# RWKV scan: in-place decayed states on TensorE, a predicated copy, one running sum per direction, and a new order of pieces

### What is the reference?

```python
def step(S, inp):
    r_t, w_t, k_t, v_t, a_t, b_t = inp
    sa = jnp.einsum("bhvk,bhk->bhv", S, a_t)
    S = S * w_t[:, :, None, :] + sa[..., :, None] * b_t[..., None, :] + v_t[..., :, None] * k_t[..., None, :]
    return S, jnp.einsum("bhvk,bhk->bhv", S, r_t)
...
kk = kk / jnp.maximum(jnp.sqrt(jnp.sum(kk * kk, axis=-1, keepdims=True)), 1e-12)
k_dir = heads(k[None] * (1.0 + (iclr - 1.0) * k_a))
o_f, s_f = _wkv7_scan(r_h, decay_h[0], k_dir[0], v_h, -kk, kk * iclr_h[0], s0_f, False)
o_b, s_b = _wkv7_scan(r_h, decay_h[1], k_dir[1], v_h, -kk, kk * iclr_h[1], s0_b, True)
```

### What does the change do?

- The running sum of the log decays is one scan for each direction, the backward one over reversed tokens. The two exclusive sums and their exponential go: the negated key is multiplied with the decay of the neighbouring token, and GpSimd writes the chunk's first token (`first_tokens`).
- The chunk-end decays are copied by GpSimd (`ends`) into a table by step, not by VectorE.
- The state is added into PSUM by a product with the identity on TensorE, in front of W. GpSimd's decayed copies (`Sd`) go, and VectorE updates all states of a step in one multiplication.
- The across product Y is copied out of PSUM unmasked, by ScalarE (it was multiplied with a mask by VectorE), and the level's result is put into F by a predicated copy under that mask (it was added).
- The sum of the scaled keys (`kr`) is a piece of its own, and ORDER is new. Key rate (`b0`) and scaled key (`b`, `k`, `kd`) stay on VectorE.

```diff
--- before.py
+++ after.py
@@ -1816,13 +1816,13 @@
     ident, heads, center, heads2, eye2, chunk = (T_(n) for n in ("ident", "heads", "center", "heads2", "eye2", "chunk"))
     between = T_("between").rearrange("p (l n) -> p l n", l=LEVELS)
     chosen = T_("chosen").rearrange("p (l n) -> p l n", l=LEVELS)
+    between_bits = T_("between").bitcast(mybir.dt.uint32).rearrange("p (l n) -> p l n", l=LEVELS)
     mk = tab[:, TAB["mk_f"][0]:TAB["mk_b"][1]].rearrange("p (d q n) -> p d q n", d=2, q=2)
     HEADS = (slice(0, 64), slice(64, 128))
     at_chunk = lambda c: slice(c * C, (c + 1) * C)
     CHUNK = [0, 1, 6, 7, 8, 2, 3, 4, 5, 9]
     PLACE = [CHUNK.index(c) for c in range(NC)]
     crossed = lambda c: PLACE[c] // 5
-    unit = lambda d, c: d * NC + c
     RING, WU, SS, WIDE = 2, 4, 5, 6
     U_AT = 4 * C
     MAIN, CHAIN, POST, PREP = 0, -1, -2, 1
@@ -1830,31 +1830,32 @@
     CHAINS = [("s", 0, list(range(CS)), 0, 0), ("s", 1, list(range(CS - 1, -1, -1)), 0, 1),
               ("p", 0, list(range(CS, NC)), 1, 2), ("p", 1, list(range(NC - 1, CS - 1, -1)), 5, 2)]
     STEPS = [[(s, d, n - at, cs[n - at], q) for s, d, cs, at, q in CHAINS if 0 <= n - at < len(cs)] for n in range(CS)]
+    END_AT = [next(n + 1 for n, chains in enumerate(STEPS) if ("p", d, 1) in [x[0:3] for x in chains]) for d in range(2)]
     has_state = lambda s, m: not (s == "p" and m == 0)
     has_next = lambda s, m: not (s == "s" and m == CS - 1)
     step_of = {(d, c): (n, s, m, q) for n, chains in enumerate(STEPS) for s, d, m, c, q in chains}
 
-    ORDER = [("center*", 1), ("sums", 1), ("sb", 1, 0), ("sums*", 1), ("lora", 1, 0, 0), ("W*", 1, 0), ("sb*", 1, 1), ("U", 1, 0), ("std", 1),
...
+    ORDER = [("kd", 2, 1), ("ka", 2, 1), ("exps", 2, 1), ("U", 2, 6), ("Y*", 2, 4), ("T", 2, 4), ("ar", 2, 1), ("S", 2, 6), ("kr", 2, 1),
...
     OF = {}
-    for base, names in ((MAIN, "sb sb* sk sk* V V* tb tb* tk tk* C F0 CT CT* T T* Y Y* Z Z* M1 Q"), (CHAIN, "W W* U U* S S* Sd O O* fin fin*"),
-                        (POST, "center center* out"), (PREP, "keys lora lora* scan exps b0 ka kd tilde ar bonus_in bonus bonus*"),
+    for base, names in ((MAIN, "sb sb* sk sk* V V* tb tb* tk tk* C F0 CT CT* T T* Y Y* Z Z* M1 Q"), (CHAIN, "W W* U U* S S* O O* fin fin*"),
+                        (POST, "center center* out"), (PREP, "keys lora lora* scan exps end edge b0 ka kd kr tilde ar bonus_in bonus bonus*"),
                         (None, "sums sums* std rstd wider spread spread*")):
         for n in names.split():
             OF[n] = base
@@ -1873,7 +1874,7 @@
             elif 0 <= s + base < KE or (name in ("fin", "fin*") and s + base == -1):
                 yield (name, s + base, *at)
 
-    SLOTS = range(-2, KE + 5)
+    SLOTS = range(-3, KE + 9)
     ring, wide_before = {}, {}
     jobs, wide_last = [], None
     for e in SLOTS:
@@ -1894,7 +1895,7 @@
         kk, kr = sb("e_kk", [P, T]), sb("e_kr", [P, T])
         bon = [sb(f"e_bon{b}", [P, T]) for b in range(3)]
         ab = [sb(f"e_ab{b}", [P, 2, 2, T]) for b in range(3)]
-        pcd = [sb(f"e_pcd{b}", [P, 2 * NC]) for b in range(3)]
+        pcd = [sb(f"e_pcd{b}", [P, CS - 1, 3]) for b in range(3)]
         omka = sb("e_omka", [P, KE])
         o, oc, osq = sb("e_o", [P, T]), sb("e_oc", [P, T]), sb("e_osq", [P, T])
         t20 = sb("e_sums", [P, 2, NC])
@@ -1906,14 +1907,14 @@
         CT, M1, M2T, Y = (sb(f"e_{n}", [P, NC, C]) for n in ("CT", "M1", "M2T", "Yi"))
         Q = [sb(f"e_Q{b}", [P, 2, NC, C]) for b in range(2)]
         W_sb, U_sb = sb("e_W", [P, 3, C]), sb("e_U", [P, CS, 3, C])
-        S_at, Sd = sb("e_S", [P, CS, 3, C]), sb("e_Sd", [P, 3, C])
-        Sfin, stn, st0 = sb("e_Sfin", [P, 2, C]), sb("e_stn", [P, 2, C]), sb("e_st0", [P, 2, C])
+        S_at = sb("e_S", [P, CS, 3, C])
+        stn, st0 = sb("e_stn", [P, 2, C]), sb("e_st0", [P, 2, C])
         s_l = {n: st.enter_context(nc.semaphore(f"scan_loaded_{n}")) for n in ("r", "k", "v", "z", "w2", "a2", "st")}
         s_y = st.enter_context(nc.semaphore("scan_y_stored"))
         s_n = st.enter_context(nc.semaphore("scan_state_stored"))
         pe_, ac_, dv_, po_ = (Steps(nc, st, f"scan_{n}", M) for n in ("pe", "act", "dve", "pool"))
         wide = ps[:, WIDE:WIDE + 2, :].rearrange("p b n -> p (b n)")
-        TAKER = {"sb": dv_, "sk": dv_, "V": ac_, "tb": ac_, "tk": ac_, "CT": ac_, "T": dv_, "Y": dv_, "Z": dv_, "O": ac_,
+        TAKER = {"sb": dv_, "sk": dv_, "V": ac_, "tb": ac_, "tk": ac_, "CT": ac_, "T": dv_, "Y": ac_, "Z": dv_, "O": ac_,
                  "center": ac_, "lora": ac_, "sums": dv_, "spread": dv_, "bonus": dv_}
 
         def waiter(eng):
@@ -1935,6 +1936,7 @@
                     if name in do:
                         do[name](*at)
 
+        chunks = lambda x: x.rearrange("p (c t) -> p c t", t=C)
         spread_over = lambda m, n: m.rearrange("p (o n) -> p o n", o=1).to_broadcast([P, n, m.shape[1]])
         grouped = lambda a: a.rearrange("p (g c) n -> p g c n", g=2)
         over_groups = lambda m: m.rearrange("p (o c n) -> p o c n", o=1, c=1).to_broadcast([P, 2, 5, C])
@@ -2016,19 +2018,29 @@
             def _(po):
                 wait = waiter(po)
 
-                def decayed(i, n):
-
-                    for s, d, m, c, q in STEPS[n]:
-                        if not (has_state(s, m) and has_next(s, m)):
-                            continue
-                        if n:
-                            wait(dv_, "S", i, n - 1)
-                        else:
-                            wait(ac_, "S0", i)
-                            wait(dv_, "end", i, 1)
-                        u = unit(d, c)
-                        po_.did(nc.gpsimd.tensor_scalar(Sd[:, q, :], S_at[:, n, q, :], pcd[i % 3][:, u:u + 1], None, MUL), ("Sd", i, n))
-                walk({"Sd": decayed})
+                def ends(j, d):
+
+                    wait(ac_, "exp", j, d)
+                    if j >= 3:
+                        wait(dv_, "S", j - 3, CS - 2)
+                    e1 = chunks(ab[j % 3][:, 1, d, :])
+                    pc = pcd[j % 3]
+                    if d == 0:
+                        po_.did(nc.gpsimd.tensor_copy(pc[:, :, 0], e1[:, 0:CS - 1, C - 1]))
+                        po_.did(nc.gpsimd.tensor_copy(pc[:, 1:3, 2], e1[:, CS:NC, C - 1]), ("end", j, d))
+                    else:
+                        po_.did(nc.gpsimd.tensor_copy(pc[:, :, 1], e1[:, CS - 1:0:-1, 0]))
+                        po_.did(nc.gpsimd.tensor_copy(pc[:, 5:7, 2], e1[:, NC - 1:CS - 1:-1, 0]), ("end", j, d))
+
+                def first_tokens(j):
+
+                    wait(dv_, "took", "spread", j - PREP, 1)
+                    if j >= 3:
+                        wait(pe_, "O", j - 3)
+                    for d, at in enumerate((0, C - 1)):
+                        po_.did(nc.gpsimd.tensor_scalar(chunks(ab[j % 3][:, 0, d, :])[:, :, at], chunks(kk[:, :])[:, :, at], -1.0, None, MUL), ("edge", j))
+
+                walk({"end": ends, "edge": first_tokens})
 
             @block.tensor
             def _(pe):
@@ -2056,6 +2068,7 @@
                         for d in (0, 1) if part == 2 else (part,):
                             wait(dv_, "b" if name == "sb" else "k", i, d)
                             wait(dv_, "ar", i, d)
+                            wait(po_, "edge", i)
                         bank = pair_free(name, i, part)
                         for n in range(2 if part == 2 else 4):
                             for g in range(2):
@@ -2104,7 +2117,7 @@
 
                 def joined(i, lv):
                     wait(dv_, "took", "T", i, lv)
-                    wait(dv_, "took", "Y", i, lv)
+                    wait(ac_, "took", "Y", i, lv)
                     pe_.did(product(pair_free("Z", i, lv), lambda p: M2T[:, p, :], lambda p: Y[:, p, :]), ("Z", i, lv))
 
                 def from_values(i, n):
@@ -2125,6 +2138,9 @@
                         wait(dv_, "S", i, n - 1)
                     rest = [x for x in STEPS[n] if has_state(*x[0:3:2])]
                     for s, d, m, c, q in rest:
+                        if has_next(s, m):
+                            tiles(ps[:, SS, at_chunk(q)], eye2, S_at[:, n, q, :], 0, q == 0, False)
+                    for s, d, m, c, q in rest:
                         last = tiles(ps[:, WU, at_chunk(q)], ab[i % 3][:, 0, d, at_chunk(c)], S_at[:, n, q, :], crossed(c), False, q == rest[-1][4])
                     pe_.did(last, ("W", i, n))
 
@@ -2139,11 +2155,9 @@
                         wait(ac_, "S0", i)
                         for d in range(2):
                             wait(ac_, "took", "tk", i, d)
-                    opened = True
                     for s, d, m, c, q in STEPS[n]:
                         if has_next(s, m):
-                            tiles(ps[:, SS, at_chunk(q)], Kt[i % 2][:, d, PLACE[c], :], V[i % 2][:, PLACE[c], :], crossed(c), opened, False)
-                            opened = False
```

(79 more changed lines are left out.)

### Where does the old version spend its time?

One profiled execution on the slowest core, in us unless ns is written; L12 is line 12 of the kernel. 1 busy time (PEld: TensorE's weight loads), 2 busy tenths in 40 slices (PEclk: granted clock), 3 DMA queues, 4 the chain that ended last, 5 costly groups with the idle time before them and its releaser, 6 DMA issues. The chain is left out here.

```text
span 2824.4 us, 72603 instructions
## 1 busy us (share of the span) xinstructions
PE 2554.6 (90%) x33002; PEld 1738.7 (62%) x33002; DVE 1799.1 (64%) x2772; ACT 658.0 (23%) x1202; POOL 442.8 (16%) x548
## 2 busy tenths in 40 slices
PE   6999999989999689999999994788888889988699
PEld 2777777634454343467777773677777777777443
DVE  4656565578999802355544445889998989897101
ACT  3101000112111102210000114445545544552100
POOL 2444444300000001000000000112211211111100
PEclk8999999989999899999999996899999999999699
DMA  5232323511322065323233221011111111110351
GB/s 208 81 109 92 103 94 106 200 45 47 103 75 66 10 229 192 112 88 119 99 121 121 99 81 59 20 42 32 46 36 37 38 40 42 31 45 17 111 196 52
DMA packets 180393, 243.12 MB, mean 86 GB/s; under 512 B 22472, under 2 KB 127256, under 8 KB 178933
## 3 DMA queue, kind: packets, MB, share of 16 engines
q1 hardware_dynamic: 167890, 194.97, 21.4%
q0 software_dynamic: 11552, 43.27, 3.8%
q10 hardware_dynamic: 644, 0.24, 0.0%
HBM read 184.95 MB, written 53.49 MB: 84 GB/s over the span
## 5 line engine op out<-in xcount | busy, mean ns | idle before, releaser
L2030 POOL TENSOR_SCALAR e_Sd<-e_S,e_pcd 128x64 f32<-128x64 f32 x256 | 165.4, 662 | 773.8 <-DVE e_S L108 310.9
L105 PE MATMUL ps<-hT_sum,hS 128*128 128x320 f32 x768 | 217.1, 433 | 0.0
L105 PEld LDWEIGHTS ps<-hT_sum,hS 128*128 128x128 f32 x768 | 143.8, 190 | 55.6
L105 PE MATMUL ps<-m_w,m_y 128*128 128x320 f32 (+1 forms) x496 | 166.4, 491 | 0.0
L105 PE MATMUL ps<-hT,hw 128*128 128x320 f32 x512 | 150.9, 439 | 9.0 <-DVE hT L113 9.0
L105 PE MATMUL ps<-f_w,f_y 128*128 128x512 f32 x320 | 141.1, 604 | 10.5 <-DMA f_y<-scratch_y_d 9.7
L105 PEld LDWEIGHTS ps<-m_w,m_y 128*128 128x128 f32 x496 | 94.6, 193 | 63.7 <-issue 36.3
L105 PEld LDWEIGHTS ps<-hT,hw 128*128 128x128 f32 x512 | 98.9, 193 | 50.4 <-issue 11.0
L1251 POOL DMA_DIRECT2D scratch_rkvz_d<-m_w x64 | 34.6, 541 | 559.6 <-DVE m_w L116 438.2
L105 PEld LDWEIGHTS ps<-f_w,f_y 128*128 128x128 f32 x320 | 61.7, 194 | 89.5 <-issue 77.8
L105 PE MATMUL ps<-m_o,m_y 128*128 128x320 f32 (+2 forms) x416 | 114.8, 433 | 0.0
(11 more groups left out here) (317 smaller groups left out, 5595.1 us busy)
## 6 DMA issues: line engine op xcount, KB each, us to landing
hw<-in_hy_w_in SPq DMA_DIRECT2D x64, 512.0 KB, 5.1
scratch_rkvz_d<-m_w POOLq DMA_DIRECT2D x64, 320.0 KB, 2.7
m_room<-in_ada_w SPq DMA_DIRECT2D x24, 512.0 KB, 6.4
scratch_vx_d<-hot POOLq DMA_DIRECT2D x32, 320.0 KB, 5.2
conv_room<-scratch_vx_d SPq DMA_DIRECT2D x8, 1280.0 KB, 9.1
aw<-in_ada_w SPq DMA_DIRECT2D x8, 1024.0 KB, 17.7
f_w<-in_rw_w_o SPq DMA_DIRECT2D x32, 256.0 KB, 3.9
m_x<-in_rw_w_k SPq DMA_DIRECT2D x6, 1024.0 KB, 5.6
```

The lines of the kernel that those rows point to most:

```text
L105: return nc.tensor.matmul(out, lhsT, rhs, start=first, stop=last)
L2030: po_.did(nc.gpsimd.tensor_scalar(Sd[:, q, :], S_at[:, n, q, :], pcd[i % 3][:, u:u + 1], None, MUL), ("Sd", i, n))
```

### What were the times without the change?

| | |
|---|---|
| median of 3 runs | 2832.91 us (2828.93 to 2837.72) |
| the profiled execution | its own time is not recorded apart from the three runs; its span is 2824.4 us |
| TensorE (PE) busy | 2554.6 us, 90% |
| VectorE (DVE) busy | 1799.1 us, 64% |
| ScalarE (ACT) busy | 658.0 us, 23% |
| GpSimd (POOL) busy | 442.8 us, 16% |

### What did the forecast say?

VectorE, busy 90% of the scan, was taken as the limit, then TensorE at about 50 us a pair. A pair takes 52 us instead of 55, some 2.7 us for each of 16, 43 in all: 2790 us, range 2750 to 2830.

### Faster or slower?

The edit saved 0.52% of the run time.

The changed kernel takes 2819.52 us in the median (2815.63 to 2827.42, 4 runs) against 2835.31 us before (2828.93 to 2839.29, 4 runs): a ratio of 0.9948, 95% interval 0.9926 to 0.997, some 15 us or 0.5% faster. 2790 us had been forecast, three times the gain.

What follows compares the result with a forecast made beforehand.

Steps and rivals of the forecast that it cites:

- VectorE was one limit of the scan: In the scan, VectorE, busy 90% of the time, is the fuller engine by true need and stops being the limit.
- 8.9 had been counted: VectorE work leaving each pair: masked copies 4.1 us, running-sum operations 2.5, state updates some 2.3; together 8.9 of about 50 us.
- ScalarE has room for the unmasked copies: In the scan, ScalarE takes five evictions, 3.5 us a pair, loses two exponentials at 0.73 us, and stays near 55% busy.
- GpSimd for its small ones: In the scan, GpSimd, busy 19%, loses its decayed states and gets small copies.
- the sixteen added identity products: Sixteen state products more on TensorE for each pair, 64 instructions, cost 1.4 to 3 us.
- The price of 22 ns: Each of the 64 added TensorE instructions in a pair takes 22 ns or somewhat above.
- at 50 us or so of busy time: In the scan, TensorE becomes the limit at about 50 us busy; a pair takes about 52 us instead of 55.
- Part of that time is latency that closes up when the waits fall: Part of TensorE's 50 us or so of busy time a pair is latency that shrinks with its waits; no size given.
- the relief of VectorE: In the scan, 8.9 of VectorE's about 50 us a pair go; the net gain was put at 43 us in all.

### Why the gain was a third of what was forecast

The main cause: the idle time that TensorE no longer spent on VectorE it spent on waiting for its own instructions, so in the traces a pair of heads takes as long as before. TensorE's program is fetched in blocks of 256 instructions, and at the borders of these blocks it stands still ("issue", a wait for nothing else that the profile shows). From the first to the last product of a state with its keys, nearly all of the scan, it waited 66 us for VectorE before and 7 us after, and 32 us for instructions before and 91 us after. It was busy 738 us and 739 us. The busy times of that stretch (TensorE's is the first after the length) and its waits for instructions, before:

```profile
1791.05:2643.51 852.46, 738.45 (x25581) 638.01 (x25578) 738.73 (x1278) 389.83 (x789) 163.41 (x254) 0.94 0.12 36
PE ps L105 <- issue: 31.8, 44, 1.9
```

and after:

```profile
1786.13:2640.44 854.31, 739.14 (x26486) 649.37 (x26483) 625.26 (x952) 420.66 (x835) 35.71 (x84) 0.96 0.12 35
PE ps L105 <- issue: 91.1, 107, 2.6
```

The same stretch in the other runs (us; the stretch is that of one traced execution, the kernel's time a median):

| | kernel's time | stretch | TensorE busy | waits for instructions |
|---|---|---|---|---|
| changed kernel | 2819.5 | 854.3 | 739.1 | 91.1 |
| its identity products joined: as many columns, 36 matmuls fewer for each pair | 2811.4 | 839.3 | 738.1 | 74.5 |
| its identity products left out, 64 matmuls for each pair | 2790.3 | 815.0 | 715.3 | 74.1 |
| 64 matmuls of one column added for each pair | 2852.8 | 879.7 | 766.1 | 90.1 |
| 160 matmuls of each pair narrowed from 64 to 16 columns | 2838.2 | 868.3 | 754.3 | 92.1 |

To take columns away brought nothing; instructions cost, and in two ways that the kernel's time alone does not tell apart. Each small matmul takes some 25 ns of TensorE's own time, also on one column. And the waits for instructions went with the count of instructions in three of the four runs; with the one-column matmuls added they did not rise.

Point by point:

- That VectorE was one limit of the scan, and that the change takes it away: right. It was busy 90% of 500 us of the scan and is busy 77%. Over the whole run its busy time fell by 120.6 us (1799.1 to 1678.5), 7.5 us for each of 16 pairs, where 8.9 had been counted.
- That ScalarE has room for the unmasked copies, and GpSimd for its small ones: right. ScalarE stands at 52%, and TensorE waits for ScalarE 5 us in 500.
- That the sixteen added identity products cost 1.4 to 3 us for each pair: right in size. Without them the kernel took 2790.3 us, 1.9 us a pair less. The price of 22 ns for each of the 64 matmuls was right as well: TensorE was busy 24 us less without them, 23 ns each. What it leaves out is the wait for the instructions, 17 us less without them in the trace.
- That TensorE "at 50 us or so of busy time" becomes the limit and a pair takes 52 us: this is the step that failed. It leaves TensorE some 2 us of idle time in a pair, and the sum has no term for TensorE's waits for its own program. Measured, TensorE idles 62 of 500 us after as it did 60 before, some 7 us in each pair's 55, and 54 of the 62 us are waits for instructions. A pair takes what it took: the first states of successive pairs come 54.8 us apart in the trace before and 55.2 us apart in the one after.
- "Part of that time is latency that closes up when the waits fall": right, but spent. At the old count of products (the identity products left out) TensorE's busy time fell from 738.5 to 715.3 us; the added products took it back to 739.1. Without them the kernel gained 42 us on the kernel before, where the forecast, with the added products counted in, gave the relief of VectorE 65 to 90 us (43 net, and 22 to 48 for the products).
- The kernel before already had such waits: 17.6 of its 60 us of idle time in 500 us. While TensorE waited for VectorE's mask products it could not use up its program, so the fetch caught up. Part of what those waits cost was therefore not there to be won. That last link is read from the two traces; no run shows it by itself.

What stays open: the two profiled executions differ by 4.4 us in span (2824.4 and 2820.0), most of it by a first chain of states that begins 5 us earlier (1791.1 and 1786.1 us), while the medians differ by 16. The profiled execution of the kernel before is among its fastest, and the other 11 us stand in no trace. So the traces show why the gain was small, and not where the measured gain lies. The new order of the pieces was not separated from the new operations. And why the next block is not asked for sooner was not found: in the changed kernel's trace each fetch takes 0.9 to 1.8 us, TensorE goes on 1.2 us or more after the block has landed, and the next fetch starts 1.05 us or more after that, so that fetches start no closer than 3.23 us in any of these kernels.

### What carries over to other kernels?

A program of many small matmuls can be held up by its own length: count TensorE's instructions, matmuls and weight loads alike, and compare the time that 256 of them take with the pace at which the instruction queue delivers, here one block every 4.0 us and never two within 3.2 us. Where idle time named "issue" stands in the middle of a product, at equal distances counted in instructions, moving work off the other engines can turn one wait into another, as it did here, and a change that adds small products to TensorE pays for the instruction, not for the columns. Read waits as a sum: a wait that vanishes is a gain only if the engine's total idle time falls with it.

### What did the runs show of the hardware?

- Four products of 64 rows and 64 columns, on alternating quarters of the array, start 14 ns apart (40 matmuls in 0.78 us); products of 64 rows and 128 columns start 55 ns apart although their rows alternate too (20 in 1.33 us). To halve the count of instructions in this way made the kernel 45 us slower.
- TensorE's program came in blocks of 16,384 bytes, 256 instructions. All of its "issue" waits from 1900 to 2400 us in the two kernels ended 1.2 to 1.6 us after a block had landed, and no two fetches started closer than 3.23 us in eight kernels.
- A matmul on one column with its weight load costs the stage about as much as one on 64 columns: 36 us against 30 us for 1,024 of them with as many weight loads.
- A predicated copy of 128x640 out of PSUM takes 0.874 us on VectorE, an addition of that size 0.816 us.
- With the output products narrowed to a quarter of their columns TensorE was busy with them as long as before, the mean granted clock was 0.94 for 0.97, and the kernel took 1.0022 of the time before for 0.9948. Whether the clock made it slower was not tried.
